# Expert weights asked for in another order: gate and up of an expert ahead of the down weights of the expert in front of it

## The chip, the core and the metric

The kernel runs on one core of a Trainium2 chip. The metric is the device time of one execution in microseconds (us), the median of several runs. The work is done by TensorE (PE, matrix products), VectorE (DVE), ScalarE (ACT) and GpSimd (POOL); SyncE (SP) issues nearly all transfers between the chip's memory (HBM) and the on-chip buffers, and the core's 16 DMA engines carry them out.

## The reference

The program is a decoder trunk of two layers on 256 tokens of width 1024, all in float32. Each layer mixes the tokens by three kinds of attention and then runs a mixture of experts. Only the second half matters here:

```python
for l in range(DEPTH):                                   # DEPTH = 2
    ...                                                  # three mixers, projection, residual
    x = x + hier_moe(rms_norm(x, norm2_g[l]), ...)

def hier_moe(x, ...):                                    # 32 experts, 2 of them chosen for each token
    ...                                                  # router: expert ids and their weights "combine"
    h = silu(einsum('nd,edf->nef', xt, w_gate)) * einsum('nd,edf->nef', xt, w_up)
    y = einsum('nef,ne,efd->nd', h, combine, w_down)
```

An expert has three weight matrices: gate and up (1024 x 256 each) and down (256 x 1024). Each is 1024 KB in float32, so an expert is 3072 KB, and the 32 experts of a layer are read once from HBM.

## The kernel before

Every engine has its own program, written out by hand, and the engines meet through semaphores. Both layers run the same program in a loop.

In the expert part the 512 pairs of token and expert are sorted by expert, and a window of 64 columns is computed per expert. `NEX = 31` experts are written out one after the other (experts 0 to 30); the last expert, and windows for experts that have more than 64 tokens, are done as "jobs" in a loop behind them (one job in layer 1, three in layer 2 with these inputs).

TensorE does one `step(e)` per expert (L1216): it waits for gate and up of expert e to land (`gu_weights`), multiplies the first half of gate and up (L1169), transposes the gated result of expert e-1 (L1174) and the output of expert e-2 (L1185), multiplies the second half (L1169) and signals `gu_done`. Then it waits for the down weights of expert e-1 and multiplies them (`finish_down(e - 1)`, L1179), and signals `y_full`. So the down weights of an expert are needed at the end of the step of the next expert.

The weights lie in `N_PLACES = 5` places (three slots of `ring`, one in `keep`, one in `arena`), used in turn: expert e goes to the place of expert e-5. Gate and up share one part of a place, down has another part, and the two parts come free apart: the first when expert e-5 has signalled `gu_done`, the second when it has signalled `y_full`. The first five experts are loaded ahead of the loop.

SP issues these loads in program order from one queue; a wait in front of one load holds back all loads behind it. `load_expert_gate_up` issues two transfers (L600), `load_expert_down` one (L603). The loop that the change touches is at L654 to L658; the first load of a job stands behind it (L662 to L670) and waits until expert 27 has signalled `y_full`.

Of the kernel before, what the change touches and what calls it, by code (L numbers as in the profile page):

```python
# [58 lines left out]
NEX = NE - 1  # L59
# [19 lines left out]
N_PLACES = len(PLACES)  # L79


def place_of(e):
    return PLACES[e % N_PLACES]
# [86 lines left out]
def trunk(nc, t, out):  # L170
    x_in, positions, rel_bias = t["x"], t["positions"], t["rel_bias"]
    ctx = ExitStack()
    with ctx:
# [5 lines left out]
        def settle(eng):  # L179


            eng.sem_inc(waits_passed, 1)
# [267 lines left out]
        gu_done = Signal("gu_done", NEX, credit=3)  # L450
# [4 lines left out]
        y_full = Signal("y_full", NEX, credit=2)  # L455
# [13 lines left out]
        def is_filled(lay, use):  # L469
            b, k = USE[use]  # L470
            return filled[b].sem, filled[b].at(lay, k)

        def is_evacuated(lay, use):
            b, k = USE[use]
            return evacuated[b].sem, evacuated[b].at(lay, k)
# [13 lines left out]
        def gu_place(e):  # L489

            p = place_of(e)
            return {"keep": keep_gu, "extra": extra_gu}[p] if p in ("keep", "extra") else w_gu(p)

        def dn_place(e):
            p = place_of(e)
            return {"keep": keep_dn, "extra": extra_dn}[p] if p in ("keep", "extra") else w_dn(p)

        def gu_landing(e):
            p = place_of(e)
            return {"keep": keep_landed, "extra": extra_landed}[p] if p in ("keep", "extra") else landed[p]  # L500

        def dn_landing(e):
            p = place_of(e)
            return {"keep": keep_down_landed, "extra": extra_down_landed}[p] if p in ("keep", "extra") else down_landed[p]
# [23 lines left out]
        def w_in_view(item):  # L528
            a, b = W_IN_ITEMS[item]
            return ring[:, ITEM_SLOT[item], 0:KM * (b - a)].rearrange("p (m n) -> p m n", m=KM)  # L530
# [3 lines left out]
        def w_out_view(half):  # L534
            return ring[:, ITEM_SLOT[5 + half], 0:KM * 512].rearrange("p (m n) -> p m n", m=KM)
# [35 lines left out]
        def moe_load(eng, l):  # L571

            def go(dst, src):
                eng.dma_start(dst, src, allow_slow_non_contiguous=True).then_inc(moe_params, 16)
            go(g2[:, :], t["norm2_g"].rearrange("l (p m) -> l p m", m=KM)[l])
            go(w_rout[:, :, 0:NG], t["moe_w_group"].rearrange("l (p m) n -> l p m n", m=KM)[l])
            go(w_rout[:, :, NG:], t["moe_w_expert"].rearrange("l (p m) n -> l p m n", m=KM)[l])
            go(b_rout[:, 0:NG], t["moe_b_group"].unsqueeze(1)[l].broadcast_to([P, NG]))
            go(b_rout[:, NG:], t["moe_b_expert"].unsqueeze(1)[l].broadcast_to([P, NE]))

        def layers(eng):

            return nc.Fori(0, DEPTH, engines=OrderedEngineSet([eng.engine]), hint_back_edge=True)
# [4 lines left out]
        @block.sync  # L588
        def _(sp):
            sp.dma_start(pos_i[:, :], positions.rearrange("b (c p) -> p (b c)", c=CH),  # L590
                         allow_slow_non_contiguous=True).then_inc(angles_dma, 16)
            a, w = C128_AT["inv_freq"]
            sp.dma_start(cst[:, a:a + w], t["c128"][:, a:a + w], allow_slow_non_contiguous=True).then_inc(angles_dma, 16)
            sp.dma_start(table_in[0:32], rel_bias).then_inc(table_dma, 16)
            sp.dma_start(buckets, t["c33"]).then_inc(table_dma, 16)
            sp.dma_start(ident, t["c128"][:, 0:128], allow_slow_non_contiguous=True).then_inc(ident_dma, 16)

            def load_gate_up(q, to, landing):
                for k, name in enumerate(("moe_w_gate", "moe_w_up")):
                    sp.dma_start(to[:, k], t[name].rearrange("l e (p m) f -> (l e) p m f", m=KM)[q]).then_inc(landing, 16)  # L600

            def load_down(q, to, landing):
                sp.dma_start(to, t["moe_w_down"].rearrange("l e (p m) d -> (l e) p m d", m=2)[q]).then_inc(landing, 16)  # L603

            def load_expert_gate_up(lay, e):
                load_gate_up(lay * NE + e, gu_place(e), gu_landing(e))

            def load_expert_down(lay, e):
                load_down(lay * NE + e, dn_place(e), dn_landing(e))

            with layers(sp) as lay:

                used = [(y_full.sem, y_full.at(lay, 0)), (slot_left.sem, slot_left.at(lay, 0)),
                        (y_full.sem, y_full.at(lay, -1)),
                        is_filled(lay, "F23"), is_filled(lay, "T4c1")]

                sp.wait_ge(y_full.sem, y_full.at(lay, -1))
                settle(sp)
                sp.dma_start(g1[:, :], t["norm1_g"].rearrange("l (p m) -> l p m", m=KM)[lay]).then_inc(g1_loaded, 16)
                for i, (a, b) in enumerate(W_IN_ITEMS):  # L620
                    sp.wait_ge(*used[i])
                    settle(sp)
                    src = t["w_in"].rearrange("l (p m) n -> l p m n", m=KM)[lay][:, :, a:b]
                    sp.dma_start(w_in_view(i), src).then_inc(landed[ITEM_SLOT[i]], 16)
                    if i == 1:
                        att_load(sp, lay)
                src = t["nsa_cmp_w1"].rearrange("l s (j b) d f -> l s (b d) j f", b=2)[lay]
                for k in range(2):
                    sp.dma_start(w_cmp1[:, k], src[k]).then_inc(cmp_landed, 16)
                moe_load(sp, lay)  # L630
                sp.wait_ge(bias_dma, 32)
                row = AH * 514
                skew = bass.AP(tensor=bias_rows.tensor, offset=P - 1, ap=[[row - 1, P], [514, AH], [1, BIASW]])
                sp.dma_start(bias_t, skew).then_inc(bias_landed, 16)
                for half in range(2):
                    sp.wait_ge(*is_filled(lay, ["T3c1", "T0c1"][half]))
                    src = t["w_out"].rearrange("l (m p) n -> l p m n", p=P)[lay][:, :, 512 * half:512 * half + 512]
                    sp.dma_start(w_out_view(half), src).then_inc(landed[ITEM_SLOT[5 + half]], 16)
                sp.wait_ge(*is_filled(lay, "T1b"))
                load_expert_gate_up(lay, 0)  # L640
                load_expert_down(lay, 0)
                sp.wait_ge(*is_evacuated(lay, f"LB{N_GROUPS_ATT - 1}"))
                load_expert_gate_up(lay, 1)
                sp.wait_ge(yA_ready.sem, yA_ready.at(lay, 1))
                load_expert_gate_up(lay, 4)
                for e, use in ((2, "wo10"), (3, "wo11")):
                    sp.wait_ge(*is_filled(lay, use))
                    load_expert_gate_up(lay, e)
                    load_expert_down(lay, e)
                load_expert_down(lay, 1)  # L650
                sp.wait_ge(*is_filled(lay, "xs7"))
                settle(sp)
                load_expert_down(lay, 4)
                for e in range(N_PLACES, NEX):  # L654
                    sp.wait_ge(gu_done.sem, gu_done.at(lay, e - N_PLACES + 1))
                    load_expert_gate_up(lay, e)
                    sp.wait_ge(y_full.sem, y_full.at(lay, e - N_PLACES + 1))
                    load_expert_down(lay, e)  # L658

                sp.wait_ge(jobs_made.sem, jobs_made.at(lay, 1))  # L660
                settle(sp)
                sp.wait_ge(y_full.sem, y_full.at(lay, max(e for e in range(NEX) if place_of(e) == JOB_SLOT) + 1))  # L662
                settle(sp)
                n_jobs, before = job_counts(sp)
                with sp.Fori(0, n_jobs) as it:
                    q = lay * NE + job_entry(sp, 1, it, NE - 1)
                    wait_job(sp, "gu_done", before + it)
                    load_gate_up(q, w_gu(JOB_SLOT), job["gu_landed"].sem)
                    wait_job(sp, "y_full", before + it)
                    load_down(q, w_dn(JOB_SLOT), job["dn_landed"].sem)  # L670

            sp.wait_ge(x_new.sem, x_new.at(DEPTH - 1, 2))
            sp.dma_start(out.rearrange("b (c p) d -> p (b c) d", c=CH), x[:, :, :]).then_inc(out_dma, 16)
            sp.wait_ge(out_dma, 16)
# [1616 lines left out]
```

## Time and profile before

| | |
|---|---|
| median of 3 runs | 916.18 us (913.98 to 918.61) |
| the profiled execution's own time | 915.86 us |
| its span, first to last instruction | 913.8 us |
| PE busy | 842.7 us, 92% of the span |
| DVE, ACT, POOL busy | 32%, 29%, 8% |
| moved by DMA | 248.94 MB, 272 GB/s over the span |
| mean granted TensorE clock | 0.993 |

The profile comes from one execution; "span" is the time from its first to its last instruction, and 2.06 us of the execution's time lie around it. PE's busy share is high in every part of the program, but a share over the whole says little of a single stretch. The profile divides the span into 40 equal slices of 22.8 us and gives what DMA moved in each; other views give the instructions in order of time, the waits, and the busy time of chosen stretches.

### The profile page before, as it was taken

The numbers are of one execution on the slowest core, as the hardware profiler recorded it, in microseconds if no ns is written. First come the engines' busy times: TensorE is split into PE (matmuls) and PEld (weight loads), VectorE is DVE, ScalarE is ACT, GpSimd is POOL, SyncE is SP. The second block draws the span as 40 slices with busy tenths as digits, with TensorE's granted clock in tenths as the row PEclk, the third lists the DMA queues.
The fourth block names the chain that finished last, engine by engine and source line by source line (L and its number), as shares of the span: only waits on it lengthen the run. The fifth ranks groups of instructions, "written<-read, shape, count | busy, mean of one in ns | idle before, by whom it ended". The sixth has DMA issues, their size and how long they took to land. (4 is left out here: it accounts for less than half of the span.)

```text
span 913.8 us, 14726 instructions
## 1 busy us (share of the span) xinstructions
PE 842.7 (92%) x4990; PEld 491.7 (54%) x4990; DVE 293.8 (32%) x843; ACT 265.5 (29%) x710; POOL 74.0 (8%) x79
## 2 busy tenths in 40 slices
PE   7999999999999988887999999999999998888877
PEld 6654876555545444444574577656554554434434
DVE  2238784441321111111213778444232111111102
ACT  3134472322222322221303437221232322222111
POOL 1180000040000000000009000004000000000000
PEclk9999999999999999999999999999999999999999
DMA  8992302738999999994629321264799999999451
GB/s 278 290 276 94 138 4 92 281 134 320 422 420 420 421 420 421 421 421 183 199 95 296 109 94 46 93 236 179 281 423 420 420 422 420 420 420 422 192 210 46
DMA packets 65769, 248.94 MB, mean 272 GB/s; under 512 B 22553, under 2 KB 26361, under 8 KB 40356
## 3 DMA queue, kind: packets, MB, share of 16 engines
q1 hardware_dynamic: 64700, 244.81, 68.6%
q0 software_dynamic: 432, 1.59, 0.8%
q10 hardware_dynamic: 568, 1.65, 0.5%
q8 instruction: 41, 0.67, 0.3%
q14 instruction: 28, 0.23, 0.1%
HBM read 246.97 MB, written 2.63 MB: 273 GB/s over the span
## 5 line engine op out<-in xcount | busy, mean ns | idle before, releaser
L1169 PE MATMUL PS<-ring,arena 128*64 128x256 f32 x1344 | 168.6, 393 | 20.4 <-DMA ring<-in_moe_w_up 18.9
L1169 PEld LDWEIGHTS PS<-ring,arena 128*64 128x64 f32 x1344 | 89.5, 135 | 99.6 <-DMA ring<-in_moe_w_up 34.4
L2183 DVE COPY arena<-PS 128x512 f32 x66 | 45.7, 692 | 268.4 <-PE PS L1185 268.4
L794 PE MATMUL PS<-ring,arena 128*128 128x512 f32 (+2 forms) x320 | 112.3, 508 | 0.0
L794 PEld LDWEIGHTS PS<-ring,arena 128*128 128x128 f32 x320 | 56.0, 189 | 50.1 <-issue 42.8
L1179 PE MATMUL PS<-ring,arena 128*64 128x512 f32 x336 | 79.4, 593 | 1.8 <-ACT arena L1539 1.8
L1536 ACT ACTIVATE arena<-PS 128x128 f32<-128x128 f32 x66 | 18.3, 277 | 156.5 <-PE PS L1169 156.5
L2180 DVE TENSOR_TENSOR arena<-arena,PS 128x128 f32<-128x128 f32 x66 | 19.0, 288 | 127.1 <-ACT arena L1536 127.1
L1169 PE MATMUL PS<-arena 128*64 128x256 f32 x384 | 49.4, 397 | 10.1 <-DMA arena<-in_moe_w_up 6.8
L1539 ACT ACTIVATE arena<-PS 128x128 f32<-128x128 f32 x66 | 18.3, 277 | 129.3 <-PE PS L1174 129.3
L1169 PE MATMUL PS<-keep,arena 128*64 128x256 f32 x384 | 48.5, 393 | 4.2 <-DMA keep<-in_moe_w_up 4.2
L1548 ACT ACTIVATE arena<-PS 128x512 f32<-128x512 f32 x66 | 39.4, 597 | 39.0 <-PE PS L1179 38.9
L1545 ACT ACTIVATE arena<-arena 128x512 f32 x60 | 38.0, 634 | 30.0 <-issue 28.2
L1179 PE MATMUL PS<-arena 128*64 128x512 f32 x192 | 45.1, 591 | 0.0
L1169 PEld LDWEIGHTS PS<-arena 128*64 128x64 f32 x384 | 27.1, 135 | 32.7 <-issue 21.2
L1185 PE MATMUL PS<-cst,arena 128*128 128x128 f32 x264 | 40.0, 274 | 5.0 <-ACT arena L1548 5.0
L1179 PEld LDWEIGHTS PS<-ring,arena 128*64 128x64 f32 x336 | 23.4, 135 | 33.3 <-issue 26.9
L1169 PEld LDWEIGHTS PS<-keep,arena 128*64 128x64 f32 x384 | 25.5, 134 | 25.8 <-DMA keep<-in_moe_w_up 7.7
L1313 ACT ACTIVATE arena<-PS 128x512 f32<-128x512 f32 (+5 forms) x50 | 25.6, 526 | 45.1 <-PE PS L1075 27.4
L1185 PEld LDWEIGHTS PS<-cst,arena 128*128 128x128 f32 x264 | 30.5, 140 | 10.7 <-ACT arena L1548 10.7
L1036 PE MATMUL PS<-ring,arena 128*128 128x512 f32 x80 | 36.2, 599 | 0.0
L721 POOL TENSOR_SCALAR arena<-arena,cols 128x256 f32<-128x256 f32 x32 | 31.0, 969 | 52.1 <-DVE arena L1679 48.9
(325 smaller groups left out, 1008.7 us busy)
## 6 DMA issues: line engine op xcount, KB each, us to landing
ring<-in_moe_w_gate SPq DMA_DIRECT2D x42, 1024.0 KB, 17.6
ring<-in_moe_w_up SPq DMA_DIRECT2D x42, 1024.0 KB, 19.7
ring<-in_moe_w_down SPq DMA_DIRECT2D x42, 1024.0 KB, 16.1
arena<-in_moe_w_down SPq DMA_DIRECT2D x24, 1024.0 KB, 17.8
ring<-in_w_in SPq DMA_DIRECT2D x6, 2048.0 KB, 9.8
keep<-in_moe_w_gate SPq DMA_DIRECT2D x12, 1024.0 KB, 17.2
keep<-in_moe_w_up SPq DMA_DIRECT2D x12, 1024.0 KB, 19.6
arena<-in_moe_w_gate SPq DMA_DIRECT2D x12, 1024.0 KB, 20.2
```

Source lines behind the costliest of these rows:

```text
L721: link(pool.tensor_scalar((both if j == 0 else tap)[:, k, :], conv_in[:, 2 * i + k, j:j + SEQ], w, None, ALU.mult))
L794: ins = pe.matmul(bank(use)[:, at0:at0 + b - a], xT[:, m, c * P:(c + 1) * P], w[:, m, a - o:b - o], start=(m == 0), stop=(m == KM - 1))
L1036: m = pe.matmul(bank(use), yT_b[i][:, c * P:(c + 1) * P], w_out_view(half)[:, 3 + i, :], start=(i == 0), stop=(i == 4))
L1169: ins = pe.matmul(PS[k * WIN:(k + 1) * WIN, u % 3, 0:FE], xw[u % 3][:, m, :], w[:, :, m, k:FE:2], start=(m == 0), stop=(m == KM - 1))
L1179: ins = pe.matmul(PS[k * WIN:(k + 1) * WIN, 4 + u % 3, :], hT[:, f, :], w[:, f, k * 512:(k + 1) * 512], start=(f == 0), stop=(f == 1))
L1185: ins = pe.transpose(PS[:, 7, j * P:(j + 1) * P], yw[u % 3][:, j * P:(j + 1) * P], ident)
L1313: ins = act.activation(dst, src, ACT.Copy, **kw)
L1536: return act.activation(sg, PS[:, u % 3, 0:P], ACT.Silu)
L1545: act.activation(xw[u % 3], xs[:, :, bass.ds(o, WIN)], ACT.Copy).then_inc(xw_ready.sem, 1)
L1548: return act.activation(yw[u % 3], PS[:, 4 + u % 3, :], ACT.Copy)
L2180: return dve.tensor_tensor(h, sg, PS[:, u % 3, P:2 * P], ALU.mult)
L2183: return dve.tensor_copy(ysT[:, :, bass.ds(o, WIN)].rearrange("p (k j) n -> p k j n", k=2), PS[:, 7, :].rearrange("p (j k n) -> p k j n", ...
```

## The change

In the loop over the experts that are written out, SP asks for gate and up of expert e first and for the down weights of expert e-1 after that. Before, down of e-1 stood ahead of gate and up of e. Each load keeps the wait that guards its own place. The loop makes one more round, in which only the last down weights are left to load.

```diff
-                for e in range(N_PLACES, NEX):
-                    sp.wait_ge(gu_done.sem, gu_done.at(lay, e - N_PLACES + 1))
-                    load_expert_gate_up(lay, e)
-                    sp.wait_ge(y_full.sem, y_full.at(lay, e - N_PLACES + 1))
-                    load_expert_down(lay, e)
+                for e in range(N_PLACES, NEX + 1):
+                    if e < NEX:
+                        sp.wait_ge(gu_done.sem, gu_done.at(lay, e - N_PLACES + 1))
+                        load_expert_gate_up(lay, e)
+                    if e > N_PLACES:
+                        sp.wait_ge(y_full.sem, y_full.at(lay, e - N_PLACES))
+                        load_expert_down(lay, e - 1)
```

SP's instructions at the head of the loop before: experts 5 and 6, with the semaphore that each waits for (`ISA` and `REGISTER_ALU` carry waits and addresses; `ring`, `keep` and `arena` hold the places).

```order
L600 ISA [waits gu_done]
L600 DMA ring<-in_moe_w_gate 128x2048
L600 DMA ring<-in_moe_w_up 128x2048
L657 REGISTER_ALU
L603 DMA ring<-in_moe_w_down 128x2048 [waits y_full]
L655 REGISTER_ALU
L600 ISA [waits gu_done]
L600 DMA keep<-in_moe_w_gate 128x2048
L600 DMA keep<-in_moe_w_up 128x2048
L603 DMA arena<-in_moe_w_down 128x2048 [waits y_full]
```

The same place now: experts 5 and 6, and the down weights of expert 5 behind both.

```order
L600 ISA [waits gu_done]
L600 DMA ring<-in_moe_w_gate 128x2048
L600 DMA ring<-in_moe_w_up 128x2048
L656 REGISTER_ALU
L600 ISA [waits gu_done]
L600 DMA keep<-in_moe_w_gate 128x2048
L600 DMA keep<-in_moe_w_up 128x2048
L659 REGISTER_ALU
L603 DMA ring<-in_moe_w_down 128x2048 [waits y_full]
```

Down of expert 5 (`ring`) has moved behind gate and up of expert 6 (`keep`).

SP's instructions at the end of the loop before: experts 29 and 30, ahead of the jobs.

```order
L600 ISA [waits gu_done]
L600 DMA arena<-in_moe_w_gate 128x2048
L600 DMA arena<-in_moe_w_up 128x2048
L603 DMA arena<-in_moe_w_down 128x2048 [waits y_full]
L655 REGISTER_ALU
L600 ISA [waits gu_done]
L600 DMA ring<-in_moe_w_gate 128x2048
L600 DMA ring<-in_moe_w_up 128x2048
L603 DMA ring<-in_moe_w_down 128x2048 [waits y_full]
L662 REGISTER_ALU [waits jobs_made]
```

The same place now.

```order
L600 ISA [waits gu_done]
L600 DMA arena<-in_moe_w_gate 128x2048
L600 DMA arena<-in_moe_w_up 128x2048
L603 DMA ring<-in_moe_w_down 128x2048 [waits y_full]
L656 REGISTER_ALU
L600 ISA [waits gu_done]
L600 DMA ring<-in_moe_w_gate 128x2048
L600 DMA ring<-in_moe_w_up 128x2048
L603 DMA arena<-in_moe_w_down 128x2048 [waits y_full]
L603 DMA ring<-in_moe_w_down 128x2048 [waits y_full]
L664 REGISTER_ALU [waits jobs_made]
```

Each down stands one expert later, and the last two follow one another ahead of the jobs. The instructions of the other engines stand as they stood.

## Rows read from the trace of the kernel before

**Rows 1.** The page: the span, PE, granted clock and DMA rate in 40 slices.
```profile
span 913.8 us, 14726 instructions
...
PEclk9999999999999999999999999999999999999999
...
GB/s 278 290 276 94 138 4 92 281 134 320 422 420 420 421 420 421 421 421 183 199 95 296 109 94 46 93 236 179 281 423 420 420 422 420 420 420 422 192 210 46
```

**Rows 2.** Waits of PE: who waited for what, us in total, times, longest.
```profile
PE PS L1169 <- DMA ring<-in_moe_w_up: 18.9, 17, 2.2
PE PS L1169 <- DMA arena<-in_moe_w_up: 6.8, 6, 1.1
...
PE PS L1169 <- DMA keep<-in_moe_w_up: 4.2, 4, 1.1
```

**Rows 3.** Busy time by stretch, of which the last two columns (DMA share, GB/s) count.
```profile
core 0: us, PE busy (x) PEld busy (x) DVE busy (x) ACT busy (x) POOL busy (x), PEclk, DMA share, GB/s
651.00:652.00 1.00, 1.00 (x6) 0.28 (x4) 0.29 (x1) 0.54 (x2) 0.00 (x0) 1.00 0.97 410
652.00:653.00 1.00, 1.00 (x10) 0.43 (x8) 0.00 (x0) 0.63 (x2) 0.00 (x0) 1.00 0.45 188
653.00:654.00 1.00, 1.00 (x12) 0.63 (x10) 0.00 (x0) 0.33 (x1) 0.00 (x0) 1.00 0.51 82
318.00:408.00 90.00, 77.17 (x540) 38.62 (x540) 11.76 (x24) 20.36 (x48) 0.00 (x0) 1.00 1.01 421
754.00:844.00 90.00, 76.91 (x540) 38.56 (x538) 11.76 (x24) 20.65 (x48) 0.00 (x0) 1.00 1.01 421
215.50:222.00 6.50, 6.50 (x49) 3.38 (x47) 0.98 (x2) 2.07 (x5) 0.00 (x0) 1.00 0.76 260
652.00:658.00 6.00, 6.00 (x47) 3.25 (x45) 0.98 (x2) 1.58 (x5) 0.00 (x0) 1.00 0.77 268
853.00:854.00 1.00, 1.00 (x8) 0.29 (x4) 0.44 (x1) 0.00 (x0) 0.00 (x0) 1.00 0.12 49
```

**Rows 4.** PE in order of time, layer 2: start, us, line, what, idle before.
```profile
648.93 2.04 PE L1169 MATMUL PS<-keep,arena 128*64 128x256 f32 x16
650.80 1.88 PE L1179 MATMUL PS<-ring,arena 128*64 128x512 f32 x8
...
741.22 1.98 PE L1169 MATMUL PS<-keep,arena 128*64 128x256 f32 x16
...
747.40 1.98 PE L1169 MATMUL PS<-ring,arena 128*64 128x256 f32 x16
...
829.90 2.04 PE L1169 MATMUL PS<-ring,arena 128*64 128x256 f32 x16 [1.05 <-DMA ring<-in_moe_w_up]
...
837.46 2.06 PE L1169 MATMUL PS<-arena 128*64 128x256 f32 x16 [1.13 <-DMA arena<-in_moe_w_up]
```

**Rows 5.** The chain that ended last, end of layer 2's expert loop: start, us, what.
```profile
817.51 27.25 DMA ring<-in_moe_w_up
844.81 2.04 PE PS L1169 x13
...
849.52 1.74 PE PS L1179 x8
...
852.60 1.89 PE PS L1179 x8
...
858.95 3.79 PE PS L1169 x32
```

**Rows 6.** SP's transfers in order of time, experts 5 and 6 of layer 2.
```profile
645.94 0.33 SPq L600 DMA_DIRECT2D ring<-in_moe_w_gate  x1
646.36 0.38 SPq L600 DMA_DIRECT2D ring<-in_moe_w_up  x1
652.73 0.33 SPq L603 DMA_DIRECT2D ring<-in_moe_w_down  x1
653.32 1.30 SPq L600 DMA_DIRECT2D keep<-in_moe_w_gate  x1
654.70 0.38 SPq L600 DMA_DIRECT2D keep<-in_moe_w_up  x1
```

**Rows 7.** The page: transfers of up into the ring: count, KB each, median us to landing.
```profile
ring<-in_moe_w_up SPq DMA_DIRECT2D x42, 1024.0 KB, 19.7
```

**Rows 8.** Waits of SP: who waited for what, us in total, times, longest.
```profile
SPq L603 <- PE PS L1179: 170.3, 52, 6.7
```

## The prediction

> **What bounds the kernel now.** I began with the slices of the page [rows 1]. The granted clock stands at 9 tenths or more in all of them, so no slice is slow for its clock. The DMA row says more: in slices 11 to 18 and 30 to 37, which are the two expert parts, it stands at 420 to 423 GB/s, as if against a ceiling, while it is lower and uneven elsewhere. The busy time by stretch confirms it over 90 us in each layer: 421 GB/s, DMA share 1.01 [rows 3]. Then the waits of PE: in L1169, the gate and up products, PE waits 18.9 + 6.8 + 4.2 = 29.9 us in 27 waits, and always for the up matrix, the last transfer ahead of a step [rows 2]. PE's own order of time shows where. From expert 16 to 17 a step takes 747.40 - 741.22 = 6.18 us and waits for nothing; between experts 28 and 29 it takes 837.46 - 829.90 = 7.56 us with about 1.1 us of idle time before it [rows 4]. An expert is three transfers of 1024 KB [rows 7], 3.146 MB, and at 421 GB/s that takes 7.47 us. So the first half of the expert loop goes at PE's pace while the weights fall behind, and in the second half (14 steps a layer at most) DMA sets the pace. The last up of the loop takes 27.25 us from issue to landing, and PE's step of expert 30 starts at 844.81, 0.05 us after it lands [rows 5]. The loop ends when the stream of transfers lets it, not when PE could: at 6.18 us a step PE would start expert 30 at 747.40 + 13 x 6.18 = 827.7, 17.1 us sooner.
>
> A change in the order of loads can therefore gain in two ways only: less must pass ahead of the last up, or the stream must begin to flow without a gap sooner.
>
> **The order.** Before, the stream ran: down of e-1, gate of e, up of e. Now down of e-1 follows up of e. Ahead of every up there is one transfer of 1024 KB less: 1.049 MB / 421 GB/s = 2.49 us. Every step that DMA paces starts that much sooner, but it is one shift for the whole loop, since each expert still needs 7.47 us of stream. For two layers: 4.98 us.
>
> What is late next is down of e-1. It lands 2.49 us behind up of e. PE asks for it after both halves of gate and up: in expert 30's step that is 849.52 - 844.81 = 4.71 us after the start [rows 5]. So 2.2 us are to spare, and the down stays hidden beside the gate and up products. Down of 30 lands two transfers behind up of 30, 4.98 us, and is asked for after 852.60 - 844.81 = 7.79 us: 2.8 us to spare.
>
> **The gap at the start of the stream.** The swap also takes gate and up of e out from behind a wait. Down of e-1 waits for `y_full` of e-6; gate and up of e wait for `gu_done` of e-5, which comes before it. For expert 6 of layer 2, PE's row of the second half ends at 648.93 + 2.04 = 650.97 (`gu_done`), and the down product at 650.80 + 1.88 = 652.68 (`y_full`) [rows 4]. SP issued down of 5 at 652.73 and gate and up of 6 at 653.32 and 654.70 [rows 6]. Now SP can issue gate of 6 near 651.1, some 2.2 us sooner. Up to 652 the engines still carry gate and up of expert 5, at 410 GB/s; then they run dry: 188 GB/s and 82 GB/s in the two microseconds after it [rows 3]. With two transfers in the queue at 651.1 to 652.5 they should not run dry. From there on it is 421 GB/s to the end of the loop, so what is gained here reaches the last up.
>
> Its price: in 652 to 658 DMA moved 6.0 us x 268 GB/s = 1.61 MB, which takes 3.82 us at 421: 2.18 us lost. In layer 1 the same gap lies in 215.5 to 222: 6.5 x 260 = 1.69 MB, 4.01 us, 2.49 us lost [rows 3]. By the share instead of the bytes the loss is 6.0 x 0.23 = 1.38 us and 6.5 x 0.24 = 1.56 us; this counts an engine as busy while its first data is still under way. I take the bytes, since landing depends on them: 2.18 + 2.49 = 4.67 us, with 2.94 us as the low end.
>
> **What costs nothing.** The number of transfers, their size and their destinations stay. SP is not the bound: it waits 170.3 us at L603 for `y_full` [rows 8], and most of that wait now falls at `gu_done` instead. The load behind down of e-1 is gate and up of e+1, whose `gu_done` always comes after that down's `y_full`, so the waiting down holds up nothing; if it did, by one PE product of 1.88 us [rows 4], the gap term would be gone and the order term would stay. Down itself is issued later by the issue of gate and up at most, 654.70 + 0.38 - 653.32 = 1.8 us at the start [rows 6], and has a whole step to spare there. Behind the loop, the first job's weights follow down of 30 in the stream. The stream has run out by 854 (49 GB/s in the microsecond before [rows 3]), and its last transfer is the job's down, so gate and up of the job landed by about 851.5. PE takes them at 858.95 [rows 5], 7.4 us later. PE now comes 2.49 + 2.18 = 4.7 us sooner and the stream 2.2 us, so 4.9 us are left.
>
> **The sum.** 4.98 + 4.67 = 9.65 us, from the profiled execution's own 915.86 us (the span and 2.06 us around it): 906.2 us. That execution lies 0.3 us under the median of the runs, 916.18, so the two may be compared as they stand. With the low end of the gap it is 915.86 - 7.92 = 907.9.
>
> The Trainium skill (DMA: Bandwidth & Descriptors, section Bandwidth) puts the share of HBM bandwidth of one core at about 358 GB/s when both cores of the memory are streaming, and at 425 GB/s for one core alone with 16 MB. The trace's 421 [rows 3] agrees with the second. By the first, a transfer would take 2.93 us and the order term would be 5.9 us.
>
> **Rivals.**
>
> *The up does not wait for the down in front.* If the transfers in flight end in another order than they were asked for, putting the down behind gives nothing, and only the gap is gained: 915.86 - 4.67 = 911.2 us. Against it: up of 30 landed at 844.76 [rows 5], and four transfers were then still to come (down of 30 and the job's three), 4 x 2.49 = 9.96 us, which gives 854.7; the last bytes were seen moving up to 854 [rows 3]. That is the order of asking, within a microsecond. The Trainium skill (same page, section Queues, rings and completion order) says that the 16 engines finish independently, so that transfers need not complete in the order in which they were issued. Chance 0.07.
>
> *The gap stays.* The engines run dry at the start for another reason, as the slow start of a transfer whoever precedes it; only the order counts: 915.86 - 4.98 = 910.9 us. For it: 82 GB/s at a share of 0.51 in 653 to 654 shows that starting is slow by itself [rows 3]. Against it: in the long stretches one transfer follows another at 421 with no dip. Chance 0.08.
>
> *Nothing is gained.* PE reaches the last experts sooner, but waits as long elsewhere, at down or at the job's gate: 915.9 us. The spare times of 2.2, 2.8 and 4.9 us above speak against it. Chance 0.06.
>
> *The down is late.* A down that lands more than 4.71 us behind the up in front stops PE in the middle of a step. The gains of 2.49 and 2.18 us pay for that up to 9.4 us; from there the loop ends later than before. If down lagged by a whole further expert, 2.49 + 7.47 + 2.49 = 12.45 us, the loss would be 3.1 us in layer 2 and, with its larger gap, 2.8 us in layer 1: 921.8 us. It would need SP to hold the down back although its semaphore has come, and in the program nothing stands between them but two issues. Chance 0.05.
>
> **How the numbers follow.** The forecast has 0.74. The predicted time is 906.2 us. Its own range, from the two ends of the gap and the spread of the runs (2.2 us below the median, 2.4 above), is 904 to 910. For 8 in 10 I let it reach to the two rivals with half of the gain: 903.5 to 912. A measurement of this kernel tells 0.5% (4.6 us) from no change. The forecast is 1.05% and passes this bound but for its last few hundredths (0.72 of 0.74); the two half gains stand close to it, at 0.51% and 0.54%, and go half to faster. A run of the case without gain may fall beyond the bound on the slow side by its spread, which I count with 0.01. Faster 0.79, same 0.15, slower 0.06.
>
> **What would show it.** In the profile after: PE's waits for up at L1169 still there, in fewer steps (some 19 in place of 27) and with the same 1.1 us each; the first of them about 3 to 4 steps later in each layer; 7.5 us a step from there on; no PE wait at L1179 for a down; DMA near 421 GB/s from the issue of expert 6 on, without the dip in the two microseconds behind expert 5; PE's step of expert 30, counted from expert 0 of its layer, 4.7 to 5.0 us sooner. If the dip stays, the gap term was wrong; if PE waits at L1179, the spare time of the down was.

## The result and the profile after

The changed kernel took 916.83 us (median of 20 runs, 911.18 to 919.68). The kernel before, run beside it 20 times, took 921.85 us (913.98 to 929.48). The ratio is 0.9946 with a 95% interval from 0.9927 to 0.9964: 0.54% faster, where 1.05% had been forecast, and the time itself lies above the range of 903.5 to 912. The profiled execution of the changed kernel took 917.32 us, 1.5 us more than the one of before that the prediction stood on.

The page of the changed kernel: its span, and its slices of the granted clock and of the DMA rate.

```profile
span 914.4 us, 14726 instructions
...
PEclk9999999889999999999999999998999999999999
...
GB/s 279 296 271 92 138 3 92 285 130 306 421 420 420 420 421 419 421 421 196 197 99 296 104 102 38 92 247 167 267 420 420 420 421 420 421 421 421 210 207 46
```

Against [rows 1], the two plateaus at 420 GB/s stand as they stood, but three slices of the clock row have fallen from 9 to 8.

The waits of PE after, in the order of [rows 2]: who waited for what, us in total, times, longest.

```profile
PE PS L1171 <- DMA ring<-in_moe_w_up: 13.6, 14, 1.2
PE PS L1171 <- DMA arena<-in_moe_w_up: 6.7, 4, 2.3
...
PE PS L1171 <- DMA keep<-in_moe_w_up: 2.1, 2, 1.1
```

20 waits in place of 27, and 22.4 us in place of 29.9. Two waits of either count belong to the second and third job of layer 2 and not to the loop. The first wait of a layer comes at expert 22 in both layers, where it came at experts 18 and 19. No wait for a down stands in the list.

SP's transfers after, experts 5 and 6 of layer 2, which answer to [rows 6].

```profile
649.09 0.33 SPq L600 DMA_DIRECT2D ring<-in_moe_w_gate  x1
649.52 0.38 SPq L600 DMA_DIRECT2D ring<-in_moe_w_up  x1
654.31 0.33 SPq L600 DMA_DIRECT2D keep<-in_moe_w_gate  x1
654.74 0.38 SPq L600 DMA_DIRECT2D keep<-in_moe_w_up  x1
655.88 0.33 SPq L603 DMA_DIRECT2D ring<-in_moe_w_down  x1
```

Gate of 6 now follows gate of 5 after 5.2 us (7.4 us before), and down of 5 is issued 1.1 us behind the issue of up of 6.

PE after, in order of time: the first step of each layer's expert loop and the first half of the last.

```profile
208.62 3.84 PE L1171 MATMUL PS<-ring,arena 128*64 128x256 f32 x32 [0.75 <-DVE arena L2137]
...
407.00 2.03 PE L1171 MATMUL PS<-ring,arena 128*64 128x256 f32 x16 [0.88 <-DMA ring<-in_moe_w_up]
...
645.07 3.84 PE L1171 MATMUL PS<-ring,arena 128*64 128x256 f32 x32 [0.74 <-DVE arena L2137]
...
843.71 2.02 PE L1171 MATMUL PS<-ring,arena 128*64 128x256 f32 x16 [0.98 <-DMA ring<-in_moe_w_up]
```

The same two rows of layer 1 and the first of layer 2 in the kernel before; the last is in [rows 5].

```profile
205.42 3.84 PE L1169 MATMUL PS<-ring,arena 128*64 128x256 f32 x32 [0.74 <-DVE arena L2135]
...
408.76 2.03 PE L1169 MATMUL PS<-ring,arena 128*64 128x256 f32 x16 [0.91 <-DMA ring<-in_moe_w_up]
...
641.91 3.84 PE L1169 MATMUL PS<-ring,arena 128*64 128x256 f32 x32 [0.74 <-DVE arena L2135]
```

From the first step to the last, the loop took 408.76 - 205.42 = 203.34 us and 844.81 - 641.91 = 202.90 us before, and takes 407.00 - 208.62 = 198.38 us and 843.71 - 645.07 = 198.64 us now. So the loops are 4.96 and 4.26 us shorter, 9.2 us in all, and yet the span of the profile is 0.6 us longer. The missing 9.8 us lie outside the loops. The first 3.2 us of them lie even ahead of the first instruction that the change moves: layer 1's loop begins at 208.62 in place of 205.42. PE's router products and the filler products behind them (called spin in the expectations below), of layer 1 and then of layer 2, first in the kernel before and then in the changed one:

```profile
176.81 3.80 PE L1129 MATMUL PS<-w_rout,arena 128*128 128x36 f32 x32
180.41 6.13 PE L768 MATMUL PS<-cst 128*128 128x256 f32 x20
...
613.28 3.66 PE L1129 MATMUL PS<-w_rout,arena 128*128 128x36 f32 x32
616.78 6.25 PE L768 MATMUL PS<-cst 128*128 128x256 f32 x20
```

```profile
176.71 6.24 PE L1131 MATMUL PS<-w_rout,arena 128*128 128x36 f32 x32
182.76 6.97 PE L770 MATMUL PS<-cst 128*128 128x256 f32 x20
...
613.15 5.82 PE L1131 MATMUL PS<-w_rout,arena 128*128 128x36 f32 x32
618.78 7.41 PE L770 MATMUL PS<-cst 128*128 128x256 f32 x20
```

The same products take 3.28 us longer in layer 1 (6.24 + 6.97 against 3.80 + 6.13) and 3.32 us longer in layer 2 (5.82 + 7.41 against 3.66 + 6.25). The busy time by stretch shows why: the last column but two is the granted clock (first before, then after).

```profile
176.00:184.00 8.00, 8.00 (x49) 7.32 (x49) 5.45 (x23) 2.18 (x7) 1.05 (x2) 0.79 1.01 427
```

```profile
176.00:184.00 8.00, 8.00 (x43) 7.82 (x43) 3.53 (x9) 1.82 (x5) 1.05 (x2) 0.59 1.01 428
...
420.00:421.00 1.00, 1.00 (x4) 0.79 (x3) 0.00 (x0) 0.00 (x0) 0.00 (x0) 0.50 1.03 381
```

0.50 is 1.2 GHz, the lower of the two levels; a stretch between 0.5 and 1 holds some of both. The second stretch at 1.2 GHz lies right behind layer 1's loop. PE had been idle there for 0.44 and 0.70 us (waiting for ScalarE) and for 1.18 us ("issue", in which the profile shows nothing that it waited for), as it had in the kernel before; now the eight filler products ahead of the first job take 3.19 us and not 1.97. The changed kernel, then the products of the kernel before:

```profile
414.12 0.66 PE L1187 MATMUL PS<-cst,arena 128*128 128x128 f32 x4 [0.44 <-ACT arena L1550]
...
417.33 0.66 PE L1187 MATMUL PS<-cst,arena 128*128 128x128 f32 x4 [0.70 <-ACT arena L1550]
419.17 3.19 PE L770 MATMUL PS<-cst 128*128 128x256 f32 x8 [1.18 <-issue]
```

```profile
420.92 1.97 PE L768 MATMUL PS<-cst 128*128 128x256 f32 x8 [1.18 <-issue]
```

From the last step's start to the job's products it is 15.29 us in place of 14.05, and in layer 2 15.15 in place of 14.07. With the router stage that makes 8.9 of the 9.8 us.

Two theories were open. **A**: the change brings these falls of the clock, and gives half of its gain back. **B**: they come with each execution by chance in either kernel, and the first profile of before had few of them.

### The profile page after: what moved, and what is told of

It reads as the page before. It is cut to its first block and busy times, and to the rows that moved or that the text cites. A ratio compares the mean times of both kernels' runs of the same rounds, so it can differ in the third digit from the quotient of the medians.

```text
span 914.4 us, 14726 instructions
## 1 busy us (share of the span) xinstructions
PE 851.1 (93%) x4990; PEld 499.6 (55%) x4990; DVE 293.9 (32%) x843; ACT 265.5 (29%) x710; POOL 74.0 (8%) x79
## 5 line engine op out<-in xcount | busy, mean ns | idle before, releaser
L796 PE MATMUL PS<-ring,arena 128*128 128x512 f32 (+2 forms) x320 | 114.0, 514 | 0.0
L796 PEld LDWEIGHTS PS<-ring,arena 128*128 128x128 f32 x320 | 56.6, 192 | 51.1 <-issue 43.9
```

The source lines that it names most:

```text
L796: ins = pe.matmul(bank(use)[:, at0:at0 + b - a], xT[:, m, c * P:(c + 1) * P], w[:, m, a - o:b - o], start=(m == 0), stop=(m == KM - 1))
```

## The experiments

Every result below is set against runs of the kernel before made beside it, on the same chip.

**before_again**: the kernel before, no edit.

> The kernel before, unchanged, for a second profile. Both theories: from PE's first gate product of expert 0 to that of expert 30 about 203 us in each layer (203.3 and 202.9 in the first profile), and the dip in the DMA rate behind expert 5. Theory A (the fall of the granted clock comes with the change): no stretch at half clock between the end of the loop and the first job's gate products, spin ahead of the first job about 1.97 us in both layers, mean clock near 0.993. Theory B (the falls come by chance with each execution, the first profile of before had few): mean clock 0.98 to 0.985 here too, with stretches at half clock ahead of the first job in one or both layers, and a time near 921.85 us. The time itself within 0.3% of the runs of before beside it.

921.99 us (12 runs), ratio 1.0014 [0.9986, 1.0041]. The loops took 202.83 and 203.38 us. The clock was 0.987, and in this profile of the kernel before the router products of layer 1 took 5.46 us, and those of layer 2, with the filler products behind them, took:

```profile
616.31 6.08 PE L1129 MATMUL PS<-w_rout,arena 128*128 128x36 f32 x32
622.19 7.14 PE L768 MATMUL PS<-cst 128*128 128x256 f32 x20
```

So the kernel before has the same falls in the router stage. It had none ahead of the first job. Theory B had named this place too, so this run alone left it open.

**after_again**, **after_third** and **after_fourth**: the changed kernel, no edit.

> The changed kernel, unchanged, for a second profile. Both theories: loop (gate of expert 0 to gate of expert 30) 198.4 and 198.6 us, no dip behind expert 5. Theory A: again half clock at the first job in both layers, spin there 3.0 to 3.2 us in place of 1.97, 3 us in all given back, ratio about 0.994. Theory B: the half clock stretches lie elsewhere or are fewer; over the runs, time falls with the mean clock by the same slope as for before, and at equal clock the changed kernel is 9 us faster, ratio about 0.990.

> The changed kernel once more, for its clocks and times beside those of before on the same chip. Theory B (half clock comes by chance in either kernel): mean clock of the runs equal to that of before within 0.002, time at equal clock 8 to 9 us under before, ratio 0.990 to 0.992. Theory A (the change itself brings falls of the clock): mean clock lower than before's by 0.004 or more, as the first comparison suggested, ratio near 0.994, though at equal clock still 8 to 9 us faster. Loop 198.4 to 198.9 us either way.

> The changed kernel again, beside the next one on the same chip. Half clock by chance: ratio 0.990 to 0.992, 8 us under before at equal clock, mean clock of the runs as before's within 0.002. If the change brings falls of the clock: mean clock lower by 0.004, ratio 0.994.

The ratios are 0.9918 [0.9888, 0.9948] with 12 runs, 0.9915 [0.9884, 0.9947] with 6 and 0.9932 [0.9899, 0.9964] with 11. The loops of the three profiles took 198.4 to 198.9 us. In the first of them the clock was 0.993 as in the first profile of before; its router products and the products ahead of the first job took what they took there:

```profile
176.57 3.80 PE L1131 MATMUL PS<-w_rout,arena 128*128 128x36 f32 x32
180.17 6.13 PE L770 MATMUL PS<-cst 128*128 128x256 f32 x20
```

This execution took 908.27 us, 7.6 us under the 915.86 of the first profile of before at the same clock. Its two loops are 8.95 us shorter than in that profile. What is missing has a place: in layer 2's attention, which the change does not touch, 32 products (L796) took 15.70 us where they had taken 14.00 (L794), at a granted clock of 0.66 over 5 us.

Of the four profiles of the changed kernel, both layers of one and one layer of another show the slow products ahead of the first job (3.02 to 3.19 us); two profiles show none. gap_only (below), whose loop ends in the order of before, took 3.32 us there in layer 1:

```profile
421.19 3.32 PE L772 MATMUL PS<-cst 128*128 128x256 f32 x8 [1.18 <-issue]
```

So they come and go between executions of one program, and the changed order at the end of the loop is not needed for them. No profile of the unchanged kernel shows them, but these are four layers only, too few to say that it is free of them.

For each run its mean granted clock is known. Over the 83 runs of the kernel before that were made for the experiments, time falls by 6.7 us for each 0.010 of it, over the 49 runs of the changed kernel by 7.3 us. Taken to a clock of 0.985 with 7 us, the kernel before is at 922.1 us and the changed one at 914.1 us: 8.0 us, 0.87%. The first comparison alone gives 914.4 for the changed kernel, nearly the same; its runs had a mean clock of 0.9823, while the 29 later ones had 0.9848 and the 83 of before 0.9859.

Theory A as stated falls: beside the kernel before on the same chip, the mean clock of the changed one was lower by 0.0012, higher by 0.0003 and lower by 0.0021 in the three comparisons, each time less than the 0.004 that A asked for (the last just beyond the 0.002 that B allowed). What stays open is a smaller form of it: over all its runs the changed kernel's clock is 0.0022 lower than that of before, 1.5 us, but most of this comes from the first comparison, for which the clocks of the kernel before are not listed, and 0.0012 is left in the later ones.

**order_only**: the changed order, with the gap.

```diff
                 for e in range(N_PLACES, NEX + 1):
+                    if e == N_PLACES + 1:
+                        sp.wait_ge(y_full.sem, y_full.at(lay, 1))
+                        settle(sp)
                     if e < NEX:
```

> The changed order, but gate and up of expert 6 also wait until expert 0 has signalled y_full, so the gap at the start of the stream should come back. If order and gap are two separate terms: the dip behind expert 5 is there as before, and the loop is 2.5 us shorter than before in each layer (200.8 and 200.4 us), ratio about 0.995 at equal clock. If the whole gain in the loop is the gap: loop as before, 203 us, ratio 1.0. If it is all the order: 198.5 us.

**gap_only**: the order of before, but gate and up of expert 6 ahead of down of 5.

```diff
                 for e in range(N_PLACES, NEX):
-                    sp.wait_ge(gu_done.sem, gu_done.at(lay, e - N_PLACES + 1))
-                    load_expert_gate_up(lay, e)
+                    if e != N_PLACES + 1:
+                        sp.wait_ge(gu_done.sem, gu_done.at(lay, e - N_PLACES + 1))
+                        load_expert_gate_up(lay, e)
+                    if e == N_PLACES:
+                        sp.wait_ge(gu_done.sem, gu_done.at(lay, 2))
+                        load_expert_gate_up(lay, e + 1)
                     sp.wait_ge(y_full.sem, y_full.at(lay, e - N_PLACES + 1))
```

> Only gate and up of expert 6 are asked for ahead of down of expert 5; from expert 7 on the order is that of before (down of e-1, then gate and up of e). If order and gap are separate terms: no dip behind expert 5, loop shorter by 2.2 to 2.5 us a layer than before (200.9 and 200.7 us), ratio about 0.995 at equal clock. If the gain in the loop is all order: 203 us. Theory A (the clock falls because of the swapped order at the end of the loop): no half clock at the first job here. Theory B: as often as in the others.

The loops took 201.05 and 201.38 us with the order alone, 201.57 and 201.28 us with the gap closed alone, against a mean of 203.11 before and 198.60 after. Ratios: 0.9967 [0.9935, 0.9999] and 0.9977 [0.9943, 1.0011]; at a clock of 0.985 5.2 and 3.1 us under before, 8.3 together beside the 8.0 of the whole change. The second interval includes no change at all, so the gap's worth rests on the loops and on the clock-corrected times. The busy time by stretch, from 10 to 18 us behind the start of layer 1's loop, of the kernel before, the changed kernel, order_only and gap_only in turn (last column GB/s):

```profile
215.42:223.42 8.00, 8.00 (x61) 4.15 (x59) 0.98 (x2) 2.83 (x6) 0.00 (x0) 1.00 0.81 286
```

```profile
218.62:226.62 8.00, 8.00 (x61) 4.16 (x59) 0.98 (x2) 2.83 (x6) 0.00 (x0) 1.00 1.00 406
```

```profile
213.34:221.34 8.00, 8.00 (x61) 4.15 (x59) 0.98 (x2) 2.84 (x6) 0.00 (x0) 1.00 0.79 285
```

```profile
217.45:225.45 8.00, 8.00 (x61) 4.15 (x59) 0.98 (x2) 2.85 (x6) 0.00 (x0) 1.00 1.02 415
```

The dip is there where gate and up of 6 wait for `y_full`, and gone where they do not. In the loops the order alone gives 203.11 - 201.22 = 1.9 us a layer and the closed gap alone 203.11 - 201.43 = 1.7 us, 3.6 of the 4.5 us of both. In layer 2 of order_only the added wait made the dip deeper than before (238 GB/s, 3.5 us lost and not 2.2), so this run gives the order term less than it is worth: 2.6 us with its deeper dips taken out. The stretch from 10 to 40 us lost 2.2 us of stream on average in the kernel before (1.8 to 2.5, four layers of two profiles) and 0.4 us in the changed one (six layers of three). That is 2.24 - 0.37 = 1.9 us for the gap, and with 2.6 us for the order the two terms add up to the 4.5 us.

**down_two_later**: the changed kernel with the down one expert later still.

```diff
-                for e in range(N_PLACES, NEX + 1):
+                for e in range(N_PLACES, NEX + 2):
...
-                    if e > N_PLACES:
-                        sp.wait_ge(y_full.sem, y_full.at(lay, e - N_PLACES))
-                        load_expert_down(lay, e - 1)
+                    if e > N_PLACES + 1:
+                        sp.wait_ge(y_full.sem, y_full.at(lay, e - N_PLACES - 1))
+                        load_expert_down(lay, e - 2)
```

> The changed kernel with the down weights one expert later still: down of e-2 is asked for behind gate and up of e. Down of e-1 then lands 2.49 + 7.47 = 9.96 us behind up of e and PE asks for it after 4.71 us. If the down's spare time is what the rows say: PE waits at the down product in the steps that DMA paces, those steps begin at the down and not at the up, and the last step of the loop starts 1.7 us later than in the changed kernel (loop 200.3 us against 198.6; before 203.1), waits for up nearly gone. If down is hidden anyway, as it would be if the loop were bound elsewhere: another 2.5 us sooner, 196.1 us.

Ratio 0.9944 [0.9922, 0.9965]; loops 201.28 and 201.01 us, 2.5 us longer than in the changed kernel. PE's waits moved to the place that was named:

```profile
PE PS L1181 <- DMA ring<-in_moe_w_down: 16.0, 14, 2.3
PE PS L1181 <- DMA arena<-in_moe_w_down: 7.2, 7, 1.0
...
PE PS L1171 <- DMA ring<-in_moe_w_up: 2.0, 2, 1.0
```

Of the 2.5 us, 1.7 had been worked out from the down's lag. The gap can hold the other 0.8: the stretch from 10 to 18 us fell to 342 and 348 GB/s, 1.1 us more lost than in the changed kernel, as no down now stands between gate and up of 6 and those of 7. The spare time of the down is real and has an end. The end lies between a lag of one transfer behind the up and a lag of four; the last experiment finds it a little under two.

**halves**: the changed kernel with gate and up in two transfers each, first halves first, and a wait of PE for each half.

```diff
             def load_expert_gate_up(lay, e):
-                load_gate_up(lay * NE + e, gu_place(e), gu_landing(e))
+                for half, landing in ((0, first_half[place_of(e)]), (1, gu_landing(e))):
+                    ms = slice(half * KM // 2, (half + 1) * KM // 2)
+                    for k, name in enumerate(("moe_w_gate", "moe_w_up")):
+                        src = t[name].rearrange("l e (p m) f -> (l e) p m f", m=KM)[lay * NE + e]
+                        sp.dma_start(gu_place(e)[:, k, ms], src[:, ms]).then_inc(landing, 16)
...
                     if e >= 2:
                         finish_y(e - 2)
+                    pe.wait_ge(*gu_has_landed(lay, e))
                     gate_up(e, w, range(KM // 2, KM)).then_inc(gu_done.sem, 1)
```

> The changed kernel with gate and up of the experts that are written out split into two transfers each: the first half of both, which PE's first sixteen products need, is asked for and waited for ahead of the second half. If all that counts is what passes ahead of the weights that PE needs first, 1024 KB less stand ahead of a step's start: the last step starts 2.49 us sooner in each layer (loop 196.1 us), the down then lands 4.98 us after the step's start against the 4.71 that PE needs, so 2.2 us of it stay, ratio to before about 0.986 at equal clock. If smaller transfers cost stream time (512 KB each, 4 KB rows): DMA below 421 GB/s in the long stretches, and each per cent of it costs 1 us or more a layer.

Ratio 1.0 [0.9977, 1.0023]: the runs show no gain any more. The loops took 202.71 and 201.45 us, 1.0 us a layer under the kernel before and 3.5 us over the changed one, and the second expectation held. The long stretches of its profile (last column GB/s):

```profile
318.00:400.00 82.00, 71.90 (x497) 35.51 (x495) 10.88 (x23) 19.62 (x44) 0.00 (x0) 1.00 1.02 412
754.00:840.00 86.00, 76.84 (x531) 38.08 (x529) 11.36 (x24) 21.15 (x47) 0.00 (x0) 1.00 1.02 413
```

412 GB/s in place of 421 is 2.1%, nearly 4 us over the 190 us of a layer's stream, and the gap at the start lost another 1.3 us. That and the 2.5 us expected make 201.4 from 198.6; about 0.7 us more is not accounted for.

**halves_last_three**: the same split for experts 28, 29 and 30 alone.

```diff
+        split = (NEX - 3, NEX - 2, NEX - 1)
...
             def load_expert_gate_up(lay, e):
-                load_gate_up(lay * NE + e, gu_place(e), gu_landing(e))
+                if e not in split:
+                    return load_gate_up(lay * NE + e, gu_place(e), gu_landing(e))
+                for half, landing in ((0, first_half[e]), (1, gu_landing(e))):
...
```

> The changed kernel with gate and up split into halves for experts 28, 29 and 30 alone. If the split of all experts lost its gain only to the lower rate of its smaller transfers (412 in place of 421 GB/s over 190 us), then the rate over the long stretches is 421 again, three split experts cost 0.2 to 0.5 us of stream, the first half of expert 30 lands 2.5 us sooner, and the loop is 1.8 to 2.2 us shorter than in the changed kernel: 196.6 us, ratio to before 0.987. If the split has another price (the added wait in the middle of PE's step, the down that then comes 0.3 us late), the loop is 198.6 us or longer.

908.75 us (6 runs), ratio 0.9838 [0.979, 0.9885], the fastest of all, and at a clock of 0.985 3.4 us under the changed kernel. The loops took 196.38 and 196.35 us, 2.2 us a layer less than in the changed kernel. The rate over 70 us of each layer's stream (from 318 and from 754) was 419 GB/s, close to the 421 that was expected. PE in its last step of layer 2, at the first gate products and at the down of expert 29:

```profile
837.07 2.02 PE L1179 MATMUL PS<-ring,arena 128*64 128x256 f32 x16 [0.70 <-DMA ring<-in_moe_w_up]
...
842.02 1.94 PE L1189 MATMUL PS<-arena 128*64 128x512 f32 x8 [0.26 <-DMA arena<-in_moe_w_down]
```

The down is now late by 0.26 us, as 4.98 us of stream against 4.71 of work had said. From the last step's start to the first job's products it is 14.5 us in place of 14.1, so about 0.9 of the 4.5 us that both loops gain is given back there.

## Why the prediction was wrong

*What bounds the kernel.* Held. The last step of the loop starts when its up has landed, and a shift of the stream shifts it. PE's first wait came 4 and 3 experts later, as forecast.

*The order.* Held: 2.49 us a layer forecast; order_only gives 1.9, or 2.6 us with its deeper dips taken out.

*The gap.* The mechanism held, and gap_only shows it by itself (1.7 us a layer in the loops). The size was somewhat off: 2.33 us a layer on average forecast, 2.24 - 0.37 = 1.9 us measured. The first two stretches were taken for the size of the loss; over four layers of two profiles it is smaller, and a rest of 0.4 us stays. Together the loops gained 203.11 - 198.60 = 4.51 us a layer, 9.0 us in place of 9.65.

*What costs nothing.* Held. No PE wait for a down or for a job's first weights appeared; down_two_later shows what the down costs when its spare time is used up. SP's wait moved as forecast: 175.3 us of it now stand at L600 (`gu_done`) and 37.4 at L603.

*The sum* is where it went wrong, at the sentence that the profiled execution lay 0.3 us under the median of the runs, "so the two may be compared as they stand". Three runs had given the median of 916.18; 20, with these three among them, gave 921.85, and 83 later ones 921.3. Of the 10.6 us between the forecast of 906.2 and the 916.83 measured, 6.0 us lie in this starting point and 4.6 us in the gain. The profiled execution stood at a mean clock of 0.993, near the top of the 0.976 to 0.996 that the later runs of this kernel show, with a mean of 0.986; taken to 0.985 it would be at 921.5 us, where the 83 runs are at 922.1. A term of its own should have stood for that: (0.993 - 0.986) x 7 us per 0.010 = 4.9 us. With it, the forecast would have been about 911. The slope was known only from the later runs, but the range could have shown the doubt: it took 2.4 us from three runs, where single runs of this kernel spread from 914 to 929. Why the three runs lay so low stays open, as their clocks are not listed. The clock row of the page, 9 tenths in every slice, hid what stretches of 8 us show.

*The gain in the first comparison* was 5.0 us, where 9.65 had been forecast. Of the 4.6 us between them, 0.6 lie in the loops, which gained 9.0 us, and there in the size of the gap. About 1 us between the 9.0 us of the loops and the 8.0 us of the runs at equal clock is not settled. Of the last 3.0 us, 1.8 are the clock again: the 20 runs of the changed kernel stood at 0.9823, lower than in any later comparison (0.9848 in the 29 later runs). The other 1.2 us are within the interval of that comparison, 3.3 to 6.7 us.

*The rivals.* That up does not wait for the down in front fell with order_only. The Trainium skill (DMA: Bandwidth & Descriptors, section Queues, rings and completion order) says that transfers need not complete in the order of issue; on this queue they landed in it to within a microsecond, as far as the prediction's check shows (the last bytes at 854, where that order gives 854.7). That the gap stays fell with gap_only. That nothing is gained fell with the loops, which are 4.5 us a layer shorter. The late down did not come. Its mechanism is real, but by what down_two_later shows it was priced too high: by the rival the loop ends later than before from a lag of 9.4 us on, while that run, with a lag of 9.96 us, still ended it 2.0 us a layer sooner.

## What to carry to other kernels

Where a stream of loads sets the pace, as here, the order in the queue is worth one shift of the whole loop, namely what no longer passes ahead of the weights that are needed first, and not that much per step; a finer split at the last steps alone gets more of it without paying on every transfer. Work a change out by the stage that it touches and check it there: the gain of both loops was forecast to 0.7 us, their length repeated within 0.6 us in every profile of either kernel, while the whole execution moved by several us with the clock. Ahead of any sum, ask whether the profiled execution stands for the median, by its granted clock and by more runs than three.

## What the runs showed of the hardware

The granted clock of the same program differed between executions by 0.02 on average over the span, and time followed it by about 7 us per 0.010. The same 32 router products took 3.80 us in one execution and 6.24 us in another; in both, PE had waited 1.5 us for VectorE, with eight products (1.1 us together) between that wait and them. With all loads in transfers of 1024 KB the stream moved at 421 GB/s; with gate and up in transfers of 512 KB, whose rows were 4 KB in place of 8, at 412 to 413 GB/s, on the same queue and into the same places. Whether the size of the transfer or of the row did it, no run tells.
